# Loads of keys, values and queries asked for by GpSimd instead of SyncE

**Trace summary.** The page is one execution under the profiler, slowest core; times in us unless marked ns, Lnnn a source line. Parts: engine busy times, 40 slices in busy tenths (PEclk is TensorE's granted clock), DMA queues, the critical chain, the costliest instruction groups (busy, mean ns, idle before and its releaser), DMA issues.

```text
span 3032.5 us, 38526 instructions
## 1 busy us (share of the span) xinstructions
PE 2693.2 (89%) x14298; PEld 2316.1 (76%) x14298; DVE 1718.6 (57%) x2206; ACT 1060.2 (35%) x1792; POOL 640.1 (21%) x789
## 2 busy tenths in 40 slices
PE   4999995468996999988999999789999999999997
PEld 3999995366774888766777887667777898999996
DVE  3122255636773245777786447687887536644445
ACT  3111123414552122544554215455555313322222
POOL 4000023203330001332431004335443001100001
PEclk7999997788997799999999999999999999999998
DMA  7244534533546543444442624335442522322221
GB/s 289 85 142 139 143 97 138 153 124 101 131 133 145 154 134 91 118 105 111 148 131 68 196 78 124 98 101 165 122 122 81 188 70 91 110 86 84 84 83 59
DMA packets 386188, 365.40 MB, mean 120 GB/s; under 512 B 22008, under 2 KB 318320, under 8 KB 382943
## 3 DMA queue, kind: packets, MB, share of 16 engines
q1 hardware_dynamic: 383582, 354.70, 40.2%
q0 software_dynamic: 2432, 8.39, 0.8%
HBM read 294.94 MB, written 68.09 MB: 120 GB/s over the span
## 4 chain that ended last, share of the span: by engine, by line
PE 57%; DVE 12%; issue 6%; ACT 3%; DMA 3%; SPq 1%; POOL 1%; DVEq 0%; POOLq 0%; ACTq 0%
PE bank L1347 26%; PE bank L1363 14%; PE bank L1312 6%; DVE left L1577 4%; PE bank L1255 4%; PE bank L1283 3%; DVE aT L1584 3%; PE bank L1239 2%; DVE gw_lo L1640 1%; ACT beta L1410 1%; ACT bank L1411 1%; PE bank L1275 1%; DMA k_st<-kcT_scratch 1%; DVE acc L1607 1%; PE bank L1326 1%
## 5 line engine op out<-in xcount | busy, mean ns | idle before, releaser
L1347 PE MATMUL bank<-x1T,gw_hi 128*128 128x512 f32 (+1 forms) x3520 | 936.9, 355 | 2.6 <-DVE x1T L1690 2.6
L1347 PEld LDWEIGHTS bank<-x1T,gw_hi 128*128 128x128 f32 x3520 | 616.7, 189 | 91.0 <-issue 3.1
L1347 PE MATMUL bank<-x1T,gw_lo 128*128 128x512 f32 (+1 forms) x1760 | 621.0, 353 | 0.0
L1796 POOL TENSOR_TENSOR beta<-beta,left 128x512 f32<-128x512 f32 (+2 forms) x326 | 349.4, 1072 | 768.5 <-DVE left L1577 768.2
L1577 DVE TENSOR_TENSOR_SCAN left<-bank,left,zero_t 128x512 f32<-128x512 f32 (+2 forms) x326 | 363.1, 1114 | 153.3 <-ACT bank L1411 144.5
L1680 DVE TENSOR_TENSOR acc<-bank,acc 128x512 f32<-128x512 f32 x320 | 219.8, 689 | 339.9 <-PE bank L1363 339.5
L1347 PEld LDWEIGHTS bank<-x1T,gw_lo 128*128 128x128 f32 x1760 | 332.6, 189 | 48.9
L555 PE MATMUL bank<-xT,whi 128*128 128x416 f32 x1280 | 349.4, 354 | 5.3 <-DVE wlo L657 4.4
L1803 POOL TENSOR_TENSOR acc<-acc,bias 128x1024 f32<-128x1024 f32 x32 | 84.4, 2656 | 1155.7 <-ACT acc L1439 1155.6
L1363 PE MATMUL bank<-dw_hi,hT_hi 128*128 128x512 f32 x748 | 303.3, 405 | 10.7 <-DVE acc L1680 5.8
L1410 ACT ACTIVATE beta<-bank 128x512 f32<-128x512 f32 (+2 forms) x326 | 173.4, 532 | 375.0 <-PE bank L1239 373.9
(11 more groups left out here) (133 smaller groups left out, 3707.5 us busy)
## 6 DMA issues: line engine op xcount, KB each, us to landing
gw_lo_raw<-in_w_gate_dram SPq DMA_DIRECT2D x88, 512.0 KB, 3.9
gw_lo_raw<-in_w_up_dram SPq DMA_DIRECT2D x88, 512.0 KB, 4.0
dw_lo_raw<-in_w_down_dram SPq DMA_DIRECT2D x88, 512.0 KB, 4.5
k_st<-kT_scratch SPq DMA_DIRECT2D x160, 256.0 KB, 4.7
v_st<-v_scratch SPq DMA_DIRECT2D x80, 256.0 KB, 4.6
wo_raw<-in_w_out_dram SPq DMA_DIRECT2D x16, 1024.0 KB, 6.6
mixT<-mixT_scratch SPq DMA_DIRECT2D x32, 512.0 KB, 8.6
qT_scratch<-parts SPq DMA_DIRECT2D x8, 1040.0 KB, 5.7
```

The lines of the kernel that those rows point to most:

```text
L1347: m = pe.matmul(gu_bank(g, n)[:, 0:w], gw[L % 4][a][:, k, :], x1T[x][:, k, first:first + w], start=k == 0 and s == 0, stop=k == KD - 1 and ...
L1796: pool.tensor_tensor(x[:, 0:w], x[:, 0:w], left[n % RL][:, 1:w + 1], ALU.mult).then_inc(a_done, 1)
```

**Timings so far.**

| What | Value |
|---|---|
| Median time, three runs | 3031.83 us |
| The profiled execution, its own time | 3034.16 us |
| Its span | 3032.5 us |
| Busy: TensorE / VectorE / ScalarE / GpSimd | 89% / 57% / 35% / 21% |
| Second phase begins | about 505 us |
| Stretch 507 to 640 us: busy TensorE / VectorE / GpSimd | 67.0 / 66.9 / 26.7 us |
| Its granted TensorE clock, and DMA share | 0.72, 0.65 |
| Stretch 1850 to 2420 us: busy TensorE / VectorE / GpSimd | 512.1 / 428.1 / 210.0 us |
| One load of keys through SyncE, issue (median) | 0.615 us |
| The same, issue to landing (median) | 4.6 us |
| Hardware queue (SyncE's): packets, MB | 383582, 354.70 |
| Software queue (GpSimd's, first phase only): packets, MB | 2432, 8.39 |

**Reference program.**

```python
h = x @ w_in                                  # q | k | v | u
z = einsum('bqhd,bkhd->bhqk', q, k) * 64 ** -0.5
log_beta = log_sigmoid(z)
log_1m = where(mask, log_beta - z, 0.0)
after = cumsum(log_1m, axis=3, reverse=True) - log_1m
a = where(mask, exp(log_beta + after), 0.0)   # -> a @ v
mix = concat([a_out, p_out]) @ w_out
x1 = layer_norm(ALPHA * x + mix)
y = layer_norm(ALPHA * x1 + (silu(x1 @ w_gate) * (x1 @ w_up)) @ w_down)
```

**Modification.**

`load_k`, `load_v`, `load_q`, `step_of` and the table `loads_at` leave SyncE's program and stand, with the same waits, in GpSimd's. GpSimd calls the loads of a step ahead of its carry and its product of that step, and the first loads of the next block at the same step of the mixing as SyncE did. SyncE keeps weights, mix, tokens, parameters and stores.

```diff
@@ SyncE
-            def load_k(j): ...
-            def load_v(j): ...
-            def load_q(j): ...
-            def step_of(ld, lag, b): ...
-            loads_at = {} ...
             def attention(b, s):
                 if b == 0 and s == A_STEPS[b] // 2:
                     load_x(b)
-                if s > 0 or b == 0:
-                    for f, j in loads_at.get((b, s), ()):
-                        f(j)
                 u = BASE[b] + s - AT_V - 3
@@ SyncE, mixing
-                if m == MIX_SUM + 4 * nt and b < BLOCKS - 1:
-                    sp.wait_ge(m_sums, mix_count(b + 1))
-                    for f, j in loads_at.get((b + 1, 0), ()):
-                        f(j)
@@ GpSimd
+            def load_k(j):
+                ld = k_loads[j]
+                it, slot = ITEMS[macro_of_k[j]], k_st[ld.slot]
+                if ld.parts_before is not None:
+                    pool.wait_ge(z_parts, ld.parts_before)
+                elif ld.freed_by is not None:
+                    pool.wait_ge(z_done, ld.freed_by + 1)
...
+                for half in range(2):
...
+                    pool.dma_start(r32(slot[s, :, 0:w]), r32(src.rearrange("j d t -> d j t")))\
+                      .then_inc(k_loaded[ld.slot], 16)
+            def load_v(j):
...
+                if ld.parts_before is not None:
+                    pool.wait_ge(av_parts, ld.parts_before)
+                elif ld.freed_by is not None:
+                    pool.wait_ge(av_done, ld.freed_by + 1)
...
+                    pool.dma_start(...).then_inc(v_loaded[ld.slot], 16)
+            def load_q(j):
...
+                if ld.freed_by is not None:
+                    pool.wait_ge(z_done, ld.freed_by + 1)
+                if it.sample:
+                    pool.wait_ge(q_zeroed, it.head // 4 + 1)
...
+                        pool.dma_start(...).then_inc(q_loaded[ld.slot], 16)
...
             def attention(b, s):
                 lo, hi = BASE[b], BASE[b + 1]
+                if s > 0 or b == 0:
+                    for f, j in loads_at.get((b, s), ()):
+                        f(j)
                 n = lo + s
...
             def mixing(b, m):
+                if m == MIX_SUM + 4 * tiles_of(b) and b < BLOCKS - 1:
+                    pool.wait_ge(m_sums, mix_count(b + 1))
+                    for f, j in loads_at.get((b + 1, 0), ()):
+                        f(j)
                 t = m - norm_step(b)
                 if 0 <= t < tiles_of(b):
                     affine(ln_index(1, b), t)
```

More of the change, by code:

```diff
@@ L999, in _ @@
         def _(sp):
[L1000 to L1052, removed]
@@ L1064, in store_o @@
                     sp.dma_start(r32(dst), r32(src)).then_inc(o_stored, 16)
[L1066 to L1077, removed]
             def attention(b, s):
@@ L1775, in _ @@
         def _(pool):
+            def load_k(j):
[5 more added lines that the diff above has]
+                    pool.wait_ge(z_done, ld.freed_by + 1)
+                rows = slice(ld.head * HD, ld.head * HD + HD)
+                for half in range(2):
+                    s = slice(half * HD, half * HD + HD)
+                    if not it.sample:
+                        src = kT_d[:, rows, it.chunk * BW:(it.chunk + 1) * BW]
+                    elif it.chunk < 2:
+                        src = kcT_d[:, rows, it.chunk * BW:(it.chunk + 1) * BW]
+                    else:
+                        src = kT_d[:, rows, SEQ:TOK]
+                    w = DEC if it.sample and it.first else BW
+                    pool.dma_start(r32(slot[s, :, 0:w]), r32(src.rearrange("j d t -> d j t")))\
+                      .then_inc(k_loaded[ld.slot], 16)
@@ new lines, in load_v @@
+            def load_v(j):
+                ld = v_loads[j]
+                it, slot = ITEMS[macro_of_v[j]], v_st[ld.slot]
+                if ld.parts_before is not None:
+                    pool.wait_ge(av_parts, ld.parts_before)
+                elif ld.freed_by is not None:
+                    pool.wait_ge(av_done, ld.freed_by + 1)
+                if it.sample and it.first:
+                    pool.dma_start(r32(slot[0:DEC, 0, :]), r32(vs_d[ld.head])).then_inc(v_loaded[ld.slot], 16)
+                else:
+                    src = vc_d if it.sample else vp_d
+                    pool.dma_start(r32(slot[:]), r32(src[ld.head, BT * it.chunk:BT * it.chunk + BT, :, :]
+                                                .rearrange("t p x -> p t x"))).then_inc(v_loaded[ld.slot], 16)
@@ new lines, in load_q @@
+            def load_q(j):
+                ld = q_loads[j]
+                it, slot = ITEMS[macro_of_q[j]], q_st[ld.slot]
+                if ld.freed_by is not None:
+                    pool.wait_ge(z_done, ld.freed_by + 1)
+                if it.sample:
+                    pool.wait_ge(q_zeroed, it.head // 4 + 1)
+                for half in range(2):
+                    s = slice(half * HD, half * HD + HD)
+                    if not it.sample:
+                        pool.dma_start(r32(slot[s, :]), r32(qT_d[half, ld.head * HD:ld.head * HD + HD,
+                                                               it.block * BW:(it.block + 1) * BW]))\
+                          .then_inc(q_loaded[ld.slot], 16)
+                    else:
+                        for h in range(4):
+                            at0 = h * P + h * DEC
+                            row = (ld.head + h) * HD
+                            pool.dma_start(r32(slot[s, at0:at0 + DEC]), r32(qT_d[half, row:row + HD, SEQ:TOK]))\
+                              .then_inc(q_loaded[ld.slot], 16)
@@ new lines, in step_of @@
+            def step_of(ld, lag, b):
+                if ld.freed_by is None:
+                    return 0
+                return max(0, ld.freed_by - BASE[b] + lag - (ld.parts_before is not None))
+            loads_at = {}
+            for loads, macros, lag, f in ((q_loads, macro_of_q, 1, load_q), (k_loads, macro_of_k, 1, load_k),
+                                          (v_loads, macro_of_v, AT_V + 1, load_v)):
+                for j, ld in enumerate(loads):
+                    b = ITEMS[macros[j]].block
+                    loads_at.setdefault((b, step_of(ld, lag, b)), []).append((f, j))
```

**Outcome.** Change in run time: +0.61%.

| | Median us (lowest to highest, runs) | Ratio to before, 95% interval |
|---|---|---|
| Before | 3033.19 (3031.27 to 3034.91, 4) | |
| Changed | 3052.89 (3049.83 to 3053.3, 4) | 1.0061, 1.0049 to 1.0074 |

The change costs 19.7 us. The profiled executions are 15.6 us apart: 3032.5 and 3048.1 us of span. The changed kernel's is the fastest of its four, so the traces can account for 15.6 of the 19.7 us.

What follows compares the result with a forecast made beforehand. TensorE, 89% busy, was taken to bound the kernel, except in block 0's attention and the sample heads. Terms +9 +3 +2.5 -9 +8 gave about +13 us, from 3031.8 to 3045 us, range 3028 to 3063.

Steps and rivals of the forecast that it cites:

- The moved requests should hide: Blocks 1 to 3, where attention runs beside the feed-forward network: the moved requests cost nothing there.
- +9 for six heads: Block 0's attention: five requests a head, 3.8 us, ahead of carry and products; some 1.5 us shows in each, +9 us.
- +3 for the first requests: Block 0: the first thirteen requests on GpSimd cost +3 us.
- +2.5 for the block's end: Block 0's end: thirteen requests, 10 us, stand ahead of the four additions that TensorE waits for, +2.5 us.
- Block 0, the gain: -9: Block 0: query and value loads no longer queue behind SyncE's 2 MB of weights and tokens; -9 of 13 us.
- Sample heads: +8: Sample heads, 905 to 1035 us: about eight serial load waits, each +1 us landing and 0.15 us issue, +8 us.

**Why the prediction had the right side, and the wrong places.**

The time was forecast at 3045 us, with 3028 to 3063 as range, and slower as likeliest. It is 3052.9 us against 3033.2, +19.7 where +13 was said. Side and range held, but most of the sum's terms did not; that their total comes near is luck.

**The main cause of the measured outcome** is that GpSimd itself makes the requests, in the stretches where attention runs beside the feed-forward work; the largest part of it that the traces show is VectorE's subtractions of two SBUF tensors, held longer by GpSimd's arithmetic. VectorE is busy 1737.0 us for the instructions that took it 1718.6, and TensorE waits 6.2 us more for the `aT` sums behind the subtractions. It is neither GpSimd's time nor its waits. With SyncE keeping the requests and GpSimd executing memsets of the same length behind the same waits (busy 846.1 us, changed kernel 850.6), the kernel took 3032.1 us, ratio 0.9996 (0.9986 to 1.0005). With the waits alone it took 3033.0 us. With the requests kept on GpSimd but moved behind the product of their step it still took 3047.3 us, and with them a step later 3047.7 us. In all five kernels with requests on GpSimd VectorE was busy 8 to 18 us longer than in the partner without them, and in none of the three with waits or memsets in their place.

**Where it passes to the end time.** A `gw_lo` subtraction of 1.22 us is recorded with 7.93 us at 1468.25 us; GpSimd finished the addition it was in, and then ran another addition, a copy, a product and a third addition ahead of it. The `aT` sum stands behind it in VectorE's program, TensorE waited 5.84 us for that, and then ran at the lower clock level (granted clock 0.5) for 3 us. In the kernel before the same subtraction took 2.08 us. Around it the changed kernel falls behind by 5.9 us, and by 5.4 us at a second such place near 2070 us. Over the second phase such subtractions wait 84.3 us instead of 63.1, and 23.3 us of it is waiting in which a GpSimd instruction that began after them went first, which none did before. The bias additions of 2.4 us are the part that hurts most. With all but one of their 1024 columns left out in both kernels, the distance shrank from 19.7 to 11.0 us. With the `gw_lo` subtraction replaced by a reduction with a single input it only shrank to 16.0 us; there the next subtractions were held, one `hT_lo` of 0.68 us for 6.31.

The Trainium skill, "SBUF — State Buffer", section "Who interferes with whom", says that a VectorE instruction with two SBUF inputs contends with a GpSimd instruction that reads SBUF and not with one that only writes it, that the lock is exclusive, and that issue order decides who blocks. On what contends the traces agree: beside memsets alone a `gw_lo` subtraction takes 1.21 to 1.22 us, the 15 beside requests took 1.17 to 1.22 us, and beside additions they are held. On the order they differ, and the measurement decides: 18 times in the changed kernel GpSimd instructions that began after the subtraction went ahead of it.

**"The moved requests should hide" in blocks 1 to 3.** This is the step that failed. From block 0's end to the last VectorE work the changed kernel falls from 0.94 to 12.7 us behind, so 11.8 of the 15.6 us between the two profiled executions, but for the sample heads' 0.3, come from the stretch that the prediction gave nothing. It judged that stretch by TensorE's 89% busy alone. GpSimd did have the time, as the memsets show; what was missed is that its requests make VectorE's subtractions beside it wait longer, and that TensorE waits for what stands behind them.

**Block 0, the requests ahead of arithmetic: +9 for six heads, +3 for the first requests and +2.5 for the block's end.** Requests were priced at 0.76 us each; those of queries took 0.545 and of keys 0.608 us, so a head's five take 3.1 us and not 3.8. The +3 was near (the first scan came 3.7 us later), but it did not last: at 565.54 us the two kernels are even, so the +3, the +9 and the gain below came to nothing together. The +2.5 was zero: the requests there are eleven, not thirteen, they took 6.5 us instead of 10 and were through at 675.9 us, and the four additions began at 677.24 us, 677.21 before.

**Block 0, the gain: -9.** The query wait of 7.9 us went, but the chain now passes through GpSimd's requests there. Of the 5.4 us for late values 4.5 stayed. The Trainium skill, "DMA: Bandwidth & Descriptors", section "Issuing engines are not separate DMA queues", says that transfers of all issuing engines interleave on the same 16 engines and only issue time is saved; the trace agrees, with landings of 4.5 us against 4.7. Of all of block 0 the sum said +5.5; it was +0.94 us.

**Sample heads: +8, from +1 us of landing and 0.15 us of issue in eight turns (which is 9.2).** They cost 0.3 us between 892 and 1250 us. The landing time was taken from stores of small pieces in the first phase, 7.2 us; keys, values and queries land 4.5, 4.6 and 2.7 us after a request of GpSimd, against 4.7, 4.6 and 2.8 of SyncE. The Trainium skill, "DMA: Bandwidth & Descriptors", section "Latency and other measured facts", has the software path at about 1 us to the first byte against 0.6; these landings do not show that difference, and the measurement decides.

**Not foreseen: the end.** Between the last store's request and the end of the span lie 6.76 us before and 9.65 us after, +2.9.

**What stays open.** Why a waiting VectorE instruction is passed over in a kernel whose GpSimd makes requests was not shown; only that it is so with requests and not with memsets or waits. It need not be right behind one: two of the three dearest cases began 2.5 and 10.8 us after a request. Whether it is the request as an instruction of GpSimd or the software queue behind it is open too, and no run gave the requests to a third engine. Nor is every us tied to instructions that were passed over: with the requests a step later or behind the product, VectorE's extra waiting of that kind fell to about 5 us, and 13 to 14 us of loss remained. In those two kernels VectorE is still busy 8.3 and 11.4 us longer than before, TensorE waits longer for `aT` (116.1 and 119.1 us in all, 112.4 before), and the 2.9 us of the end are there. How these add up to the loss was not worked out.

**What to carry to other kernels.**

Before requests are moved to an engine with free time, ask what stands beside them there. Here GpSimd did arithmetic that reads SBUF next to VectorE instructions with two SBUF inputs, and its queue was not free, though it was busy only 21% of the time. Price a request and its landing by a transfer of the same shape, not by the nearest request in the trace. To part an instruction's time from the instruction itself, put harmless work of the same length in its place: that told more here than moving the requests about did.

**What the runs showed of the hardware.**

The held subtraction is one finding: up to four later GpSimd instructions went ahead of a waiting VectorE instruction, which is then recorded with 7.93 us. This happened 18 times in the changed kernel (15 of them within 1.2 us after a request, the others up to 10.8 us after), in all five kernels with requests in the second phase, and never in the six without.

The other is at the end. The ends of three timelines follow (start, us, line, what); SPq is SyncE asking for the last store. Before, span 3032.5 us:

```profile
3025.74 0.33 SPq L1165 DMA_DIRECT2D out_dram<-acc_s  x1
```

Changed, span 3048.1 us:

```profile
3036.09 2.34 POOL L1799 TENSOR_TENSOR acc_s<-acc_s,bias 128x1024 f32<-128x1024 f32 x1 [2.40 <-ACT acc_s L1365]
3038.45 0.34 SPq L1091 DMA_DIRECT2D out_dram<-acc_s  x1
```

With memsets of 128x480 for requests, span 3027.4 us:

```profile
3020.55 0.33 SPq L1166 DMA_DIRECT2D out_dram<-acc_s  x1
```

That is 6.76, 9.65 and 6.85 us from the same request to the end, though the same engine asks for the same store and it lands 1.9 us after the request in all three. All kernels that asked through GpSimd in the second phase (five) had 9.65 to 9.70 us, all others (six) 6.73 to 6.85, although GpSimd's last load request was 700 us earlier; all of them use GpSimd's queue in the first phase. What fills the 2.9 us, no record shows.
